# When ScalarE copies a period's first transposes: before, behind or between the exponentials of two attentions

### What is the reference?

```python
# forgetting attention, 16 heads of 64, causal
s = einsum('bhqd,bshd->bhqs', q_blk, k) + Fq[..., None] - F[:, :, None, :]
p = softmax(where(causal, s, -inf), axis=-1)
o = einsum('bhqs,bshd->bqhd', p, v)
# latent attention, 8 heads, keys of 96, values of 64, causal by chunks of 64
z = einsum('bhqd,bshd->bhqs', q_blk, k) * scale
p = softmax(where(allowed, z, -inf), axis=-1)
o = einsum('bhqs,bshd->bhqd', p, v)
```

### What does the change do?

In the forgetting attention ScalarE's copy of the period's first transposes moves from behind the two exponentials to ahead of them. In the latent one it moves from behind the second exponential to between the two; the last period, which has no exponentials, still makes its copy. The stick-breaking attention and all other engines' programs stay as they are.

```diff
         def fox_period(n):
 
             pairs = 2 * HEADS
+            if 1 <= n <= pairs:
+                turned_copy(2 * n - 2)
             if n < pairs:
                 for u in (2 * n, 2 * n + 1):
                     p, st = pw[:, u % 4, 0:tiles_of(u) * P], stat[:, u % 4]
                     act.wait_ge(s_free, u + 1)
                     A(p, p, ACT.Exp, bias=st[:, 1:2], scale=-1.0, accum_out=st[:, 2:3]).then_inc(exp_done, 1)
-            if 1 <= n <= pairs:
-                turned_copy(2 * n - 2)
...
         def mla_period(n, later=None):
...
                     A(pw[:, u % 4, 0:w], ps[:, 4 + u % 2, 0:w], ACT.Exp, bias=st[:, 1:2], scale=QK ** -0.5, accum_out=st[:, 2:3]).then_inc(s_free, 1)
-            if 1 <= n <= pairs:
+                    if n and u % 2 == 0:
+                        turned_copy(base + 2 * n - 2)
+            if n == pairs:
                 turned_copy(base + 2 * n - 2)
```

### What did one profiled run look like?

One profiled execution on the slowest core, in us unless ns is written; L12 is line 12 of the kernel. 1 busy time (PEld: TensorE's weight loads), 2 busy tenths in 40 slices (PEclk: granted clock), 3 DMA queues, 4 the chain that ended last, 5 costly groups with the idle time before them and its releaser, 6 DMA issues.

```text
span 1711.5 us, 25683 instructions
## 1 busy us (share of the span) xinstructions
PE 1648.4 (96%) x9876; PEld 1322.7 (77%) x9876; DVE 1103.5 (64%) x1735; ACT 733.8 (43%) x1118; POOL 93.3 (5%) x135
## 2 busy tenths in 40 slices
PE   5979999999999999999999999999999999999998
PEld 2768888888888877777678888888887778876787
DVE  8899898665566785665667553455774663576444
ACT  4433444332333454444454332333546673655332
POOL 0063210000000000000000000000000000000000
PEclk9989999999999999999999999999999999999999
DMA  8342672434443435342322223222322221211231
GB/s 350 108 113 78 249 253 104 148 134 168 161 147 129 152 138 198 113 147 87 108 87 101 92 78 115 98 98 70 103 99 73 74 74 44 87 56 38 85 125 50
DMA packets 50522, 202.51 MB, mean 118 GB/s; under 512 B 8273, under 2 KB 15281, under 8 KB 36737
## 3 DMA queue, kind: packets, MB, share of 16 engines
q1 hardware_dynamic: 37152, 154.52, 26.4%
q0 software_dynamic: 13280, 46.77, 8.0%
HBM read 196.38 MB, written 4.23 MB: 117 GB/s over the span
## 4 chain that ended last, share of the span: by engine, by line
PE 79%; DVE 8%; issue 5%; ACT 5%; DMA 2%; POOL 1%; SPq 1%; DVEq 0%; ACTq 0%; POOLq 0%
PE ps L567 24%; PE ps L569 23%; PE ps L568 23%; PE ps L729 2%; ACT w_hi L1149 2%; PE ps L742 2%; PE ps L754 2%; DVE w_lo L1719 1%; DMA ada<-in_ada_k 1%; PE ps L897 1%; ACT pw L1290 1%; POOL Mtz L373 1%; DVE rot L1753 1%; DVE hn L1891 1%; DVE nt L1891 0%
## 5 line engine op out<-in xcount | busy, mean ns | idle before, releaser
L567 PE MATMUL ps<-xn_hi,w_lo 128*128 128x512 f32 x1248 | 498.5, 399 | 3.7 <-DVE xn_lo L1883 1.9
L569 PE MATMUL ps<-xn_hi,w_hi 128*128 128x512 f32 x1248 | 487.4, 391 | 0.0
L568 PE MATMUL ps<-xn_lo,w_hi 128*128 128x512 f32 x1248 | 486.9, 390 | 0.0
L1719 DVE TENSOR_TENSOR w_lo<-raw,w_hi 128x2048 fp32r<-128x2048 f32 (+3 forms) x143 | 305.8, 2140 | 190.3 <-ACT w_hi L1149 190.1
L1149 ACT ACTIVATE w_hi<-raw 128x2048 fp32r<-128x2048 f32 (+4 forms) x141 | 252.0, 1787 | 158.1 <-PE ps L569 148.2
L567 PEld LDWEIGHTS ps<-xn_hi,w_lo 128*128 128x128 f32 x1248 | 234.7, 188 | 61.3 <-issue 12.9
L569 PEld LDWEIGHTS ps<-xn_hi,w_hi 128*128 128x128 f32 x1248 | 234.6, 188 | 50.2
L568 PEld LDWEIGHTS ps<-xn_lo,w_hi 128*128 128x128 f32 x1248 | 235.1, 188 | 44.6
L569 PE MATMUL ps<-act_hi,w_hi 128*128 128x512 f32 x352 | 136.9, 389 | 0.0
L567 PE MATMUL ps<-act_hi,w_lo 128*128 128x512 f32 x352 | 136.9, 389 | 0.0
L568 PE MATMUL ps<-act_lo,w_hi 128*128 128x512 f32 x352 | 136.9, 389 | 0.0
(11 more groups left out here) (462 smaller groups left out, 2522.7 us busy)
## 6 DMA issues: line engine op xcount, KB each, us to landing
raw<-in_weights SPq DMA_DIRECT2D x95, 1024.0 KB, 4.9
adaw<-in_ada_w POOLq DMA_DIRECT2D x64, 512.0 KB, 4.7
raw<-in_weights SPq DMA_DIRECT2D x18, 768.0 KB, 4.1
raw<-in_weights SPq DMA_DIRECT2D x16, 640.0 KB, 3.9
ada<-in_ada_k SPq DMA_DIRECT2D x8, 1024.0 KB, 17.8
rot<-in_ada_w POOLq DMA_DIRECT2D x16, 512.0 KB, 5.0
fbias<-f_dram SPq DMA_DIRECT2D x16, 256.0 KB, 4.3
raw<-in_weights SPq DMA_DIRECT2D x8, 512.0 KB, 3.5
```

Of the source, the lines that this page charges most:

```text
L567: pe.matmul(bank, lo_w, hi_x, start=start, stop=False)
L568: pe.matmul(bank, hi_w, lo_x, start=False, stop=False)
L569: return pe.matmul(bank, hi_w, hi_x, start=False, stop=stop)
L1719: V.tensor_tensor(lo, src, f32(hi), ALU.subtract).then_inc(split_lo, 1)
```

### What were the times without the change?

| | |
|---|---|
| time, median of 3 | 1712.49 us (1711.73 to 1714.17) |
| profiled execution: its own time, its span | 1713.18 us, 1711.5 us |
| TensorE busy | 1648.4 us (96% of the span) |
| VectorE, ScalarE busy | 1103.5 us (64%), 733.8 us (43%) |
| copies of transposes (L1281) | 128, 55.2 us, 431 ns each |
| TensorE's transposes (L742) waiting for these copies, whole kernel | 13.4 us in 21 waits |
| forgetting attention, latent attention | about 664 to 850 us, 1517 to 1592 us |

### Faster or slower?

The edit saved 0.58% of the run time.

| | before | after |
|---|---|---|
| time, median | 1712.18 us | 1702.63 us (1702.20 to 1703.18) |
| ratio, 95% interval | | 0.9942 [0.9930, 0.9954] |
| profiled execution: its time, its span | 1713.18, 1711.5 us | 1702.71, 1701.0 us |

The account below looks back on a forecast made before the run. TensorE was taken to bound both attention stages. From 1712.5 us, 8.2 us gained in the forgetting stage and 0.7 us lost in the latent one gave 1705.0 us, range 1702.8 to 1708.5.

Parts of the forecast that it names:

- TensorE bounds both stages: Both attention stages: TensorE is busy for about 96% of them, and time it gets back is kept to the end.
- the waits for the copy go: Forgetting attention: with the copy ahead of both exponentials, TensorE's waits for it, 8.7 us in 11, disappear.
- A wait is worth its listed time: Forgetting attention: the listed 8.7 us of waits, less 0.5 us given back, count as 8.2 us gained.
- All eleven waits go for good: Forgetting attention: the 0.89 us wait and the others of its kind, 8.7 us in 11 waits, go.
- give back 0.5 us: Forgetting periods without a late VectorE: exponentials start 1 to 1.6 us later; 0.5 us is allowed for this.
- The latent attention loses 0.7 us: Latent attention: the second exponential frees the scores' bank later, so the stage nets a loss of 0.7 us.
- four periods at 0.35 us: Latent attention: in four periods TensorE loses some 0.35 us each as the next scores wait, 1.4 us in all.
- eight at 0.1 to 0.15: Latent attention: two of the other three kinds of period gain 0.1 to 0.15 us each.

### Why the gain was larger than forecast

**The main cause.** In each period TensorE transposes the softmax weights of two heads, one after the other, through one PSUM bank, and ScalarE's copy of the first has to empty the bank for the second. ScalarE runs its instructions in order. Before, this copy stood behind two exponentials, and in eleven of the 32 periods of the forgetting attention these started late, because VectorE came late from a weight split to the subtraction ahead of them. Before the change, in one of these periods (start, duration, instruction, idle time before it and its releaser):

```profile
683.78 2.29 DVE L1719 TENSOR_TENSOR w_lo<-raw,w_hi 128x2048 fp32r<-128x2048 f32 x1 [4.27 <-ACT w_hi L1149]
685.99 0.68 DVE L1959 CUSTOM_DVE_ANT_0 pw<-ps,fbias 128x512 f32<-128x512 f32 x1
```

The first exponential followed at 686.72 us and the copy at 688.15 us. TensorE, busy 96% of this stage and with no other wait listed for its matmuls there, stood still until the copy had emptied the bank: 8.7 us in 11 listed waits. With the copy ahead these waits are gone. (The trace puts the idle time before the weight load of the waiting transposes, 1.29 us before 688.52 us, down to VectorE's scaling of the period's weights, L1966. They did not wait for it: after the change the same transposes start at 686.09 us and that scaling only at 686.37 us.) The forgetting stage shrank from 202.8 to 193.8 us. With this part of the change alone the kernel took 1704.06 us instead of 1712.66 us; with the copy ahead only in ten periods that had a wait, 1704.52 us; with it ahead only in the other 22, 1714.32 us, not faster. The Trainium skill, TensorE: Matmul & The Clock Gate, section "Architectural detail: the array is 16× 32×32, not 1× 128×128", calls ScalarE's and VectorE's queues strict FIFO. By that rule a copy whose data are ready still waits behind an exponential whose data are not; the trace agrees, with transposes issued at 685.30 us and copied at 688.15 us.

**Step by step.**

1. *TensorE bounds both stages, is busy for about 96% of them, and keeps what it gets back; the waits for the copy go.* Right for the forgetting stage (184.4 of the 192 us from 658 to 850 us, 96%): the copy ahead in ten periods alone gave 8.1 us. The latent stage is looser, 68.0 of the 75 us from 1517 to 1592 us, 91%.
2. *A wait is worth its listed time.* This step failed: the forgetting stage was forecast to gain 8.2 us (8.7 us listed less 0.5 us given back) and gained 9.0 us. Ten of the eleven waits are listed with about 7.1 us, but their periods shrank by 9.0 us. One of them: 0.89 us listed, while the period from scores to scores went from 7.32 to 6.23 us, 1.09 us. The list counts from the end of the matmul before, and dense matmuls overlap. These are TensorE's rows of that period before the change:

```profile
687.03 0.39 PE L568 MATMUL ps<-xn_lo,w_hi 128*128 128x512 f32 x1
687.26 0.40 PE L569 MATMUL ps<-xn_hi,w_hi 128*128 128x512 f32 x1
688.55 0.30 PE L742 MATMUL ps<-ident,pw 128*128 128x128 f32 x1 [0.89 <-ACT sq L1281]
```

   Starts of dense matmuls stand 0.23 us apart though each shows 0.39 us. The transposes started 1.29 us after the matmul before them instead of 0.23 us, as they do after the change (685.86 and 686.09 us): 1.06 us lost where the list says 0.89. Taken so, the ten waits come to 8.7 us; the last 0.3 us of the 9.0 are not explained. The Trainium skill, Perfetto Trace Analysis, section "Tensor Engine Instruction (MATMUL, LD_WEIGHTS)", states that the end shown for TensorE is computed and not observed. The trace agrees as far as it can: of this period's 1.09 us the starts account for all but 0.03 us, the shown end for all but 0.20 us.
3. *All eleven waits go for good.* Wrong for one. In period 25, counted from 0, 1.59 us of waiting for the copy became 1.54 us of waiting for the low part of a head pair's output, since the splitting of that output stands behind the same late exponentials. The period went from 7.60 to 7.57 us. This miss and the one before pull against each other.
4. *The exponentials that now start 1 to 1.6 us later give back 0.5 us.* Counted from the scores, the first exponential of the periods not behind a weight split started 0.9 to 2.1 us later, and they gave back nothing: the periods without a wait kept their length within 0.03 us. A price there is all the same: with the copy ahead only in the 22 other periods, later exponentials pushed back a weight split of ScalarE, and the last of the waits left grew from 1.08 to 1.44 us. In the full change that wait is gone.
5. *The latent attention loses 0.7 us.* This step failed too, also in sign, and by more: its stage shrank by 1.0 us, both in the full change and with this part alone. The terms named in the forecast summed to a loss of 0.2 to 0.6 us, not 0.7: four periods at 0.35 us against eight at 0.1 to 0.15. The mechanism held, since in later periods with 256 keys the second exponential frees the scores' bank later and the next scores wait. The sizes were off. Such a period lost 0.28 us (from weight load to weight load of the scores), not 0.35: the chain of copy, exponential and read ended 1.04 us behind the first transposes instead of 1.28, as ScalarE's instructions follow one another 0.1 us closer than a sum of their durations says. Only three of the four lost; the stage's first period with 256 keys went from 3.27 to 3.12 us by the same mark, and by the starts of the scores the first group of four gave 0.6 of the 1.0 us. Why it gained there was not followed up. The later periods with 384 and 512 keys gained 0.21 and 0.18 us each. TensorE's listed waits for the copy fell by 4.0 us (from 4.5 to 0.5), but its weight loads for the scores now wait 4.3 us for exponentials instead of 1.2. With the copy between the exponentials only in the periods with 384 and 512 keys the stage took 62.2 us instead of 62.9, which ties the loss to the later 256-key periods.

So two terms were mis-sized, and both the same way: the forgetting stage's 8.2 us measured 9.0, and the latent stage's loss of 0.7 us was a gain of 1.0. With either of them right the sum would have been 1704.2 or 1703.3 us, inside the range. By the stages the change is worth 10.0 us; the medians show 9.6. The latent share is shown by the traces alone: with that part alone the kernel took 1712.76 us against 1712.66 us, and its interval of a tenth of a per cent (1.7 us) on either side is wider than the effect.

### What carries over to other kernels?

Put a copy that frees a bank for the bounding engine ahead of work on the same in-order engine that depends on a third, possibly late engine; only the periods in which that third engine is late will pay. Price a wait of TensorE by the distance between starts, with and without it, and not by the listed idle time; take as marks instructions that wait in neither trace, or the starts of their weight loads. Listed waits can be worth more (in the forgetting stage 7.1 us were worth 9.0) or far less (in the latent one 4.0 us were worth 1.0, as another wait took their place). Before booking a removed wait as gain, look at the next thing the engine needs from the same late chain: if it arrives no earlier, the wait only moves. Look also at what the engine does behind the work that is now later: here a weight split went 0.4 us later with it.

### What did the hardware show beyond that?

A ScalarE instruction can start before the one before it is shown as ended: the exponential at 1575.12 us stands 0.11 us ahead of the end of the copy (1574.95 + 0.28 us). Sums of ScalarE durations therefore run long, here by 0.22 us in a chain of copy, exponential and read (0.95 us summed, 0.73 us from first start to last end).

The bank seems to come free only with the read of the accumulator behind an exponential: the scores' weight load started at 1575.73, just behind the read's end at 1575.68, while the exponential's own had come at 1575.59. No run tested this by itself.
